# Projections' weights split again for the second block of tokens, instead of stored to HBM split and loaded back

### What does this kernel compute?

```python
for layer in range(DEPTH):                       # 2
    hn = rmsnorm(x, norm_mix[layer])
    if layer % 2 == 0:
        mix, ... = mixer_even(hn, ...)           # hn @ w_in -> GLA and retention scans -> @ w_out
    else:
        mix, ... = mixer_odd(hn, ...)            # hn @ w_in -> mLSTM scan and RG-LRU -> @ w_out
    x = x + mix
    x = x + swiglu(rmsnorm(x, norm_ffn[layer]), ffn_w_up[layer], ffn_w_down[layer])
return rmsnorm(x, norm_final), ...states
```

### What was edited?

No block counts as a second one, and none is kept. With that, the loads, splits and waits that hang on `second` take the raw path for all blocks of weights, and the items `ws` (two stores to HBM for each kept block) are not made. The stores' semaphores stay at zero, so loads no longer wait for stores of the same slot. ACT and Pool make 64 more splits.

```diff
-        seen, self.second = set(), {}
-        for n, s in enumerate(self.blocks):
-            self.second[n] = s in seen and not isinstance(s, tuple) and s % NB < B_FFN
-            seen.add(s)
-        self.again = [n for n in self.second if self.second[n]]
-        self.kept = [n for n, s in enumerate(self.blocks) if not self.second[n] and not isinstance(s, tuple) and s % NB < B_FFN]
+        self.second = dict.fromkeys(range(len(self.blocks)), False)
+        self.kept = []
         self.loads, self.splits, self.stores, at, split = {}, {}, {}, [0] * 4, 0
```

### What did one profiled run look like?

The page is one execution under the profiler, slowest core; times in us unless marked ns, Lnnn a source line. Parts: engine busy times, 40 slices in busy tenths (PEclk is TensorE's granted clock), DMA queues, the critical chain, the costliest instruction groups (busy, mean ns, idle before and its releaser), DMA issues.

```text
span 2451.5 us, 37584 instructions
## 1 busy us (share of the span) xinstructions
PE 2423.9 (99%) x15528; PEld 2187.7 (89%) x15528; DVE 969.0 (40%) x1712; ACT 868.1 (35%) x1153; POOL 1159.7 (47%) x933
## 2 busy tenths in 40 slices
PE   9999999999999999999999999999999999999998
PEld 6899987787887988999999989988888889999998
DVE  4513246344435344433343434344433534222324
ACT  5431235243223365433333243354422324222223
POOL 3722147655555444635445550064455544544453
PEclk9999999999999999999999999999999999999999
DMA  9863373322323588322223274422242344223222
GB/s 330 303 225 139 141 250 121 125 69 78 116 79 134 172 279 265 123 79 86 87 72 102 97 273 168 161 91 81 74 132 96 104 155 138 87 95 95 87 87 87
DMA packets 102249, 335.91 MB, mean 137 GB/s; under 512 B 12288, under 2 KB 16192, under 8 KB 102080
## 3 DMA queue, kind: packets, MB, share of 16 engines
q1 hardware_dynamic: 102080, 333.52, 40.2%
HBM read 255.20 MB, written 76.16 MB: 135 GB/s over the span
## 4 chain that ended last, share of the span: by engine, by line
PE 91%; DVE 4%; POOL 2%; issue 1%; ACT 1%; DVEq 1%; DMA 1%; POOLq 0%; SPq 0%; ACTq 0%
PE ps L825 65%; PE ps L891 19%; POOL wl L1461 1%; PE ps L931 1%; PE ps L987 1%; PE ps L985 1%; DVE mixl L1845 0%; POOLq L1467 0%; PE ps L907 0%; PE ps L1048 0%; PE ps L1045 0%; PE ps L991 0%; PE ps L942 0%; POOL rsA L1473 0%; DMA wr<-in_wblk 0%
## 5 line engine op out<-in xcount | busy, mean ns | idle before, releaser
L1461 POOL TENSOR_TENSOR wl<-wr,wh 128x512 fp32r<-128x512 f32 x656 | 858.5, 1338 | 501.9 <-ACT wh L1191 501.4
L825 PE MATMUL ps<-xh,wh 128*128 128x260 f32 (+2 forms) x3296 | 881.2, 322 | 7.6 <-DVE xA L1855 2.2
L825 PE MATMUL ps<-xl,wh 128*128 128x260 f32 (+2 forms) x3296 | 867.7, 318 | 0.0
L825 PE MATMUL ps<-xh,wl 128*128 128x260 f32 (+1 forms) x3280 | 866.0, 319 | 0.0
L825 PEld LDWEIGHTS ps<-xh,wh 128*128 128x128 f32 (+1 forms) x3296 | 543.0, 187 | 62.1 <-issue 18.9
L825 PEld LDWEIGHTS ps<-xl,wh 128*128 128x128 f32 (+1 forms) x3296 | 542.5, 187 | 44.7 <-issue 2.4
L825 PEld LDWEIGHTS ps<-xh,wl 128*128 128x128 f32 x3280 | 540.8, 188 | 44.5
L1191 ACT ACTIVATE wh<-wr 128x1024 fp32r<-128x1024 f32 (+1 forms) x332 | 342.7, 1044 | 281.0 <-DMA wr<-in_wblk 276.8
L891 PE MATMUL ps<-hidh,wh 128*128 128x260 f32 (+1 forms) x1024 | 277.2, 324 | 6.8 <-POOL wl L1461 3.0
L891 PE MATMUL ps<-hidl,wh 128*128 128x260 f32 (+1 forms) x1024 | 274.0, 321 | 0.0
L891 PE MATMUL ps<-hidh,wl 128*128 128x260 f32 (+1 forms) x1024 | 273.4, 320 | 0.0
(11 more groups left out here) (375 smaller groups left out, 2269.2 us busy)
## 6 DMA issues: line engine op xcount, KB each, us to landing
wr<-in_wblk SPq DMA_DIRECT2D x328, 512.0 KB, 3.8
split<-wh SPq DMA_DIRECT2D x64, 512.0 KB, 5.5
split<-wl SPq DMA_DIRECT2D x64, 512.0 KB, 6.7
wh<-split SPq DMA_DIRECT2D x64, 512.0 KB, 3.3
wl<-split SPq DMA_DIRECT2D x64, 512.0 KB, 4.2
xr<-in_xT SPq DMA_DIRECT2D x8, 260.0 KB, 5.8
xB<-in_xT SPq DMA_DIRECT2D x8, 260.0 KB, 5.8
out_yT<-xB SPq DMA_DIRECT2D x8, 260.0 KB, 2.3
```

Source lines behind the costliest of these rows:

```text
L825: mm = pe.matmul(ps[0:cols, b + c, 0:n], wt[:, w], xt[:, e:e + n], start=first, stop=end)
L1461: last = pool.tensor_tensor(lo[:, e], raw[:, e], hi[:, e].bitcast(F32), ALU.subtract)
```

### What were the times without the change?

| | before |
|---|---|
| median of 3 runs | 2454.54 us (2453.25 to 2456.48) |
| the profiled execution's own time | 2453.33 us, span 2451.5 us |
| PE busy | 2423.9 us (99%), clock granted 0.998 of full speed |
| POOL, DVE, ACT busy | 1159.7 (47%), 969.0 (40%), 868.1 (35%) us |
| HBM read, written | 255.20 MB, 76.16 MB |
| DMA engines' share | 40% of the span |

### What was predicted before the run?

TensorE was taken to set the time wherever the change acts. With nothing credited for removed traffic, 1.4 us added for late splits and nothing for layer 1, it forecast no measurable change: 2456 us, range 2451 to 2462 (chance 0.75).

### What happened to the run time?

The kernel needs nearly the same time, 0.26% more.

| | before | after |
|---|---|---|
| median | 2454.34 us (19 runs) | 2460.99 us (19 runs, 2457.76 to 2464.05) |
| span of the profiled execution | 2451.5 us | 2459.2 us |

The ratio is 1.0026 with a 95% interval of 1.0019 to 1.0033: the change makes the kernel 6.65 us slower. That is a quarter of a per cent and clear of the noise, where no measurable change was forecast; the time lies inside the stated range, near its upper edge.

The account below looks back on a forecast made before the run.

Parts of the forecast that it names:

- The step that failed: Layer 1's second input projection: nothing added, since the layer 1 projection with its recurrence ran under such splits without TensorE idle time.
- The half of 2.8 us: Layer 0's second input projection: splits queued between scan steps idle TensorE 1.8%, 2.8 us; half taken, 1.4 us.
- well under half busy: Second block's 24 units, 168 to 320 us: added splits cost Pool 64 us and ACT 25 us, leaving both so.
- A block's way to its slot: Weight loading: two loads, later landing after 4.2 us, become one of 3.8 us plus split of 1.0 + 2.7 us.
- The removed stores: HBM traffic: 128 stores and 64 loads of 512 KB go; credited nothing, as TensorE does not idle beside them.
- The strongest way to the other side: Split stuck behind a scan step: TensorE waits 2.7 us per chunk or more, 10 us in all, 2465 us; slower 0.18.

### Why was the prediction wrong in one step, and why its range held all the same?

**The cause of the measured outcome.** The kernel is 6.65 us slower because Pool's new subtractions hold up DVE in layer 1's second input projection, and TensorE waits there for DVE to empty PSUM. With Pool's subtractions alone put in that place, on a spare tile and with the weights loaded as before, the kernel took 2460.57 us against 2455.03 us, a ratio of 1.0022 (1.0013 to 1.0032). With ACT's copies alone put there it took 2455.20 us. With only that projection's 24 blocks of weights split twice it took 2463.03 us, and with all projection blocks but these split twice 2453.52 us.

**The sum of the loss, from the two traces.** In the changed kernel two waits of TensorE for DVE grew from 0.3 to 2.5 and from 0.9 to 4.2 us, 5.5 us together. The two units behind them (a unit is the run of matmuls for one output tile) took 7.51 and 7.49 us instead of 5.96 us, 3.1 us together, at a lower granted clock. In front of that stretch the changed kernel was 2.1 us ahead. Later one more unit took 7.28 instead of 5.79 us, 1.5 us. That is 5.5 + 3.1 - 2.1 + 1.5 = 8.0 us; the two spans differ by 7.7 us. The run with Pool's subtractions alone has 4.1 us of longer waits (0.3 to 2.4 and 0.9 to 2.9 us) and the longer later unit (7.35 us, 1.6 us more), together 5.7 us where its time grew by 5.5 us. It has neither ACT's part of the second wait, told next, nor the lower clock behind the two waits, and so stays below the 8.0 us that the run with only these 24 blocks split twice loses (2463.03 - 2455.03).

**The second wait has a part of ACT in it.** DVE's instructions of the recurrence before the second wait, before the change:

```profile
1507.17 1.28 DVE L2052 TENSOR_TENSOR_SCAN vm<-rR,hl__224,rI 128x512 f32<-128x512 f32 x1
1508.37 0.14 DVE L2055 TENSOR_TENSOR vm<-rR,h 128x8 f32<-128x8 f32 x1
```

After it, with Pool's instructions of that time:

```profile
1509.00 1.14 DVE L2046 TENSOR_TENSOR rI<-rI,rT 128x520 f32<-128x520 f32 x1 [3.65 <-ACT rT L1381]
1510.21 2.13 DVE L2048 TENSOR_TENSOR_SCAN vm<-rR,hl__224,rI 128x512 f32<-128x512 f32 x1
1512.27 1.15 DVE L2051 TENSOR_TENSOR vm<-rR,h 128x8 f32<-128x8 f32 x1
```

```profile
1507.04 2.54 POOL L1457 TENSOR_TENSOR wl<-wr,wh 128x512 fp32r<-128x512 f32 x2 [7.40 <-ACT wh L1187]
1509.99 3.41 POOL L1457 TENSOR_TENSOR wl<-wr,wh 128x512 fp32r<-128x512 f32 x2 [0.41 <-ACT wh L1187]
```

The product took 1.14 us where it had taken 0.70, the scan 2.13 instead of 1.28 and the product on 128x8 elements 1.15 instead of 0.14: 2.3 us. ACT's part: the chain to that wait goes through a table load on ACT (1.28 us), and a copy of weights stood in front of it for 0.95 us, where the queue had cost 0.04 us: 0.9 us. Together 3.2 of the 3.3 us by which this wait grew. Pool was held up too: its pair of subtractions took 3.41 us instead of 2.54. The Trainium skill, in the page SBUF — State Buffer, section Who interferes with whom, says that a DVE instruction with two SBUF inputs contends with a GpSimd instruction that reads SBUF. The trace agrees: products and sums of two SBUF tensors waited (0.22 us became 1.30), while the instruction that empties a PSUM bank with one SBUF operand kept its 0.70 us with a subtraction beside it (at 1498.88 us). The copy and the scale read one SBUF tensor each and were held up as well (0.17 us became 0.81, and 0.55 became 1.52).

**The step that failed.** The prediction added nothing for layer 1's second input projection, because layer 1's first-block projection already runs under such splits and shows TensorE busy without a gap. That term was 0 and measured 8.5 us. TensorE's idle time was the wrong row to take from that precedent; DVE's durations show the hold-up there. The groups of the kernel before, from 849 to 985 us (first block, Pool splits weights):

```profile
L2045 DVE TENSOR_TENSOR rI<-rI,xc 128x512 f32<-128x512 f32 x4 | 6.6, 1660 | 0.4
L2008 DVE TENSOR_SCALAR xc<-vm,par 128x512 f32<-128x512 f32 x4 | 4.9, 1226 | 0.5 <-issue 0.2
...
L2050 DVE TENSOR_TENSOR rI<-rI,rT 128x512 f32<-128x512 f32 x4 | 4.6, 1141 | 8.3 <-ACT rT L1385 8.3
```

And from 1460 to 1604 us (second block, no splits):

```profile
L2045 DVE TENSOR_TENSOR rI<-rI,xc 128x520 f32<-128x520 f32 x4 | 2.8, 701 | 0.4
L2050 DVE TENSOR_TENSOR rI<-rI,rT 128x520 f32<-128x520 f32 x4 | 2.8, 701 | 3.0 <-ACT rT L1385 2.7
...
L2008 DVE TENSOR_SCALAR xc<-vm,par 128x520 f32<-128x520 f32 x4 | 2.2, 546 | 0.0
```

The same three lines took 1660, 1226 and 1141 ns on the first block, each time with one of Pool's split subtractions running when they started, and 701, 546 and 701 ns on the second: the cost of Pool's splits stood in the trace of before. The first block could bear it: TensorE has no wait there. By the code, one of its units takes one of four PSUM banks and a unit of the second block two, so that DVE may lag further behind on the first; the second block's convolution also starts late, behind a load, and already left waits of 0.3 and 0.9 us before the change. That the banks make this difference is argued from the code and was not tried by a run of its own.

**The other terms.** The half of 2.8 us put down for a split late behind layer 0's scan measured nothing: TensorE was busy for 152.00 of 152 us there with three times Pool's work. The 2.8 us were scaled from 4.2 us of TensorE's idle time beside another scan, taken as the price of splits. The waits view of TensorE in that stretch, 428 to 660 us, before, names no weights:

```profile
PE ps L825 <- DVE xA L1855: 2.2, 3, 0.9
PE ps L891 <- DVE xA L1855: 1.5, 1, 1.5
```

TensorE waited for DVE there already. Two more readings were off. Pool in layer 0's second input projection was called well under half busy, though its 22.61 us and the 64 us to be added are 57% of the 152 us; 73.77 us were measured, 49%. A block's way to its slot was called about as long as before, though 3.8 + 1.0 + 2.7 us are 7.5 us against 4.2 us; TensorE waited for no weights in either second input projection all the same. The removed stores were credited with nothing; in the two traces the changed kernel is 2.1 us ahead before the bad stretch. Before, loads waited 13.1 us in total for stores of the same slot to land between 318 and 432 us, and after there is no such wait. The kernel with all but layer 1's input blocks split twice was 1.5 us faster than before in the median, with an interval that holds no change, so this gain is seen in traces and not shown in times.

**The strongest way to the other side** was stated as a split stuck behind a scan step, weights late, 2465 us. The direction came out, with 6.65 us for the 10 us stated, but by another way: no unit of TensorE waited for weights in the bad stretch. The stated 2456 us missed by 5 us. That the range to 2462 held the measured 2460.99 us was luck: none of its terms is a wait of TensorE for a DVE that Pool holds up.

### What carries over to other kernels?

Room on an engine is not enough to place work there. Pool was idle around the two waits (0.00 us busy from 1455 to 1535 us before the change) and its work fitted into its own time, but it slowed DVE, and DVE was the engine that TensorE waited for next. Before moving element-wise work to Pool, compare the mean durations of DVE's instructions with and without Pool beside them, and look for the waits in which TensorE already waits for DVE, even a few tenths of a microsecond: there little or nothing is left to take up a held-up instruction.

### What did the runs show of the hardware?

A Pool subtraction of 128x512 (about 1.27 us) that is already running held up a DVE instruction on 128x3 or 128x8 elements until it ended: 0.21 us became 1.24, 0.22 became 1.30.

The one that started first ran on. After the change a scan of DVE that started 0.22 us behind a pair of subtractions took 2.13 us instead of 1.28. With Pool's subtractions alone a scan started 0.53 us ahead of one; it kept its 1.29 us, and the subtraction took 1.83 us where most took 1.29.

The granted clock behind a wait of TensorE did not follow from the wait's length alone. The stretches view (the stretch and its length; busy time of PE, PEld, DVE, ACT and POOL; granted clock, DMA share, GB/s), after, at the two units behind the waits and at the later unit:

```profile
1478.00:1485.00 7.00, 7.00 (x48) 7.00 (x48) 0.02 (x1) 0.00 (x0) 0.00 (x0) 0.77 0.01 4
...
1515.50:1523.00 7.50, 7.50 (x50) 7.47 (x51) 0.03 (x1) 2.19 (x3) 2.53 (x2) 0.78 0.01 2
...
1887.00:1894.00 7.00, 7.00 (x25) 5.56 (x24) 4.23 (x11) 0.00 (x0) 1.16 (x2) 0.76 0.00 0
```

A mean of 0.77 lies between the two levels, 1.2 and 2.4 GHz, so a part of each stretch ran at the lower one. Behind waits of 2.5 and 4.2 us the clock fell, and with only these 24 blocks split twice it fell behind 2.4 and 4.2 us (0.79 and 0.77); with Pool's subtractions alone it stayed at 1.00 behind waits of 2.4 and 2.9 us. The fall at 1887 us has no wait in front of it, only small matmuls. It appears in the traces of the three slower kernels (7.28, 7.29 and 7.35 us for that unit) and not in the other three (5.79 us each). Behind the next such small matmuls all six traces have a slow stretch of 48 matmuls (12.47 to 12.74 us, where the 48 just before them took 10.9). Why the first fall comes with the three slower kernels was not tried and stays open.
